# A two-layer diffusion backbone step with product-key experts: the gathers beside the latent tokens' dense work in another order

## The diff under test

Beside both latent steps the events stand at other pauses. No event is added or removed, and each kind keeps its own order. u16 to u19, which stood at the two "decay" and "seg" pauses, move to heads 2, 4 and 6 and to "wo"; later u events move back accordingly until "wq"; v12 to v15 move ahead, from "wo", the last "wq" and the first "choose" to head 7 and "wo". From ("choose", 0, 1) on both tables are the same.

```diff
--- before.py
+++ after.py
@@ -1735,15 +1735,14 @@
 
 BESIDE_LATENT = {
     ("in", 2): "u0 u1 u2", ("in", 3): "u3 u4 u5", ("in", 4): "u6 u7 u8 u9", "dt": "u10 u11", "conv": "u12 u13",
-    ("decay", 0): "u14 u15", ("seg", 0): "g0 u16 u17", ("decay", 1): "w0 s0 s1 u18", ("seg", 1): "u19 v0 v1",
-    ("head", 0): "v2", ("head", 1): "v3 v4", ("head", 2): "v5", ("head", 3): "s2 v6", ("head", 4): "v7",
-    ("head", 5): "v8 v9 s3", ("head", 6): "v10", ("head", 7): "v11", "wo": "v12 u20 u21",
-    ("mid", 0): "u22", ("mid", 1): "u23 u24", ("wq", 0): "u25 u26", ("wq", 1): "u27 u28", ("wq", 2): "u29 u30",
-    ("wq", 3): "u31 v13", ("ps", 0): "g1 v14", ("choose", 0, 0): "w1 s4 s5 v15", ("choose", 0, 1): "v16",
-    ("choose", 0, 2): "v17 v18", ("choose", 0, 3): "v19", ("choose", 0, 4): "v20", ("choose", 0, 5): "v21",
-    ("choose", 0, 6): "s6 v22", ("choose", 0, 7): "v23", ("ps", 1): "v24", ("choose", 1, 0): "s7 v25 v26",
-    ("choose", 1, 1): "v27", ("choose", 1, 2): "v28", ("choose", 1, 4): "v29", ("choose", 1, 5): "v30",
-    ("choose", 1, 6): "v31", ("exp", 1): "x0"}
+    ("decay", 0): "u14 u15", ("seg", 0): "g0", ("decay", 1): "w0 s0 s1", ("seg", 1): "v0 v1",
+    ("head", 0): "v2", ("head", 1): "v3 v4", ("head", 2): "v5 u16", ("head", 3): "s2 v6", ("head", 4): "v7 u17",
+    ("head", 5): "v8 v9 s3", ("head", 6): "v10 u18", ("head", 7): "v11 v12", "wo": "v13 v14 v15 u19",
+    ("mid", 0): "u20", ("mid", 1): "u21 u22", ("wq", 0): "u23 u24", ("wq", 1): "u25 u26 u27", ("wq", 2): "u28 u29",
+    ("wq", 3): "u30 u31", ("ps", 0): "g1", ("choose", 0, 0): "w1 s4 s5", ("choose", 0, 1): "v16", ("choose", 0, 2): "v17 v18",
+    ("choose", 0, 3): "v19", ("choose", 0, 4): "v20", ("choose", 0, 5): "v21", ("choose", 0, 6): "s6 v22",
+    ("choose", 0, 7): "v23", ("ps", 1): "v24", ("choose", 1, 0): "s7 v25 v26", ("choose", 1, 1): "v27",
+    ("choose", 1, 2): "v28", ("choose", 1, 4): "v29", ("choose", 1, 5): "v30", ("choose", 1, 6): "v31", ("exp", 1): "x0"}
 
 BESIDE_OPENING = {"h": "u0 u1", ("in", 0): "u2 u3 u4", ("in", 1): "u5", ("in", 2): "u6 u7", ("in", 3): "u8 u9", ("in", 4): "u10"}
 
```

## The program it belongs to

```python
def peer_ffn(h, lp):
    ...
    g = jax.nn.softmax(top_s, axis=-1).astype(h.dtype)
    ...
        act = jnp.einsum("td,thkd->thk", xb, u_tab[ib])
        return jnp.einsum("thk,thkd->td", jax.nn.gelu(act) * gb, v_tab[ib])

def trunk_layer(x, cond, lp, layer_idx, ctx_k, ctx_v, init_f, init_b, latent):
    ...
    x = x + g1 * mix
    x = x + g2 * peer_ffn(modulate(x, lp["norm2_w"], sh2, sc2), lp)
```

## The kernel as it stood

| | before |
|---|---|
| time, median of 3 runs | 2712.59 us (2704.92 to 2712.62) |
| the profiled execution: its time, its span | 2712.62 us, 2710.8 us |
| VectorE, GpSimd, TensorE busy | 1564.2, 1466.7, 1409.8 us |
| bytes moved by DMA, mean rate | 981.74 MB, 362 GB/s |
| chain that ended last | DMA 32%, PE 21%, DVE 20%, POOL 17%, issue 8% |

### Profiler output for the unedited kernel

One profiled execution on the slowest core, in us unless ns is written; L12 is line 12 of the kernel. 1 busy time (PEld: TensorE's weight loads), 2 busy tenths in 40 slices (PEclk: granted clock), 3 DMA queues, 4 the chain that ended last, 5 costly groups with the idle time before them and its releaser, 6 DMA issues.

```text
span 2710.8 us, 20662 instructions
## 1 busy us (share of the span) xinstructions
PE 1409.8 (52%) x6664; PEld 629.0 (23%) x6664; DVE 1564.2 (58%) x4154; ACT 246.5 (9%) x555; POOL 1466.7 (54%) x1540
## 2 busy tenths in 40 slices
PE   4778574687441645555235578468731133332354
PEld 1426152255000222124001135226400000000010
DVE  0225978476888455443971077747789755457411
ACT  1212021211000011101000012111100000000000
POOL 0000444654666656446667643455476777777772
PEclk7879686999765767778667788689865566666687
DMA  6644797899999999999999989889999999999997
GB/s 274 234 191 183 292 387 296 344 356 389 357 375 412 412 414 413 389 401 415 409 402 363 409 339 364 310 325 377 338 376 351 410 409 409 409 409 410 409 410 310
DMA packets 241466, 981.74 MB, mean 362 GB/s; under 512 B 26744, under 2 KB 29176, under 8 KB 231376
## 3 DMA queue, kind: packets, MB, share of 16 engines
q0 software_dynamic: 221184, 805.40, 75.9%
q1 hardware_dynamic: 20176, 175.02, 15.9%
HBM read 977.08 MB, written 3.24 MB: 362 GB/s over the span
## 4 chain that ended last, share of the span: by engine, by line
DMA 32%; PE 21%; DVE 20%; POOL 17%; issue 8%; ACT 2%; SPq 0%; POOLq 0%; DVEq 0%; ACTq 0%
DMA work<-peer_v_in,vidx 9%; DMA rows<-peer_v_in,vidx 9%; POOL rows L657 8%; DMA rows<-peer_u_in,idx 7%; POOL work L657 6%; PE acc L954 5%; DVE rows L1641 5%; DMA work<-peer_u_in,idx 3%; PE psum L914 3%; PE psum L903 3%; PE psum L718 3%; POOL wring L657 3%; DVE work L1251 2%; DVE work L1641 2%; DMA wring<-peer_u_in,idx 1%
## 5 line engine op out<-in xcount | busy, mean ns | idle before, releaser
L657 POOL DMA_INDIRECT rows<-peer_u_in,idx x496 | 469.6, 947 | 641.2 <-DVE idx L1336 291.7
L1641 DVE CUSTOM_DVE_ANT_0 rows<-rows,h_kept 128x1024 f32<-128x1024 f32 x496 | 587.6, 1219 | 241.6 <-DMA rows<-peer_u_in,idx 233.7
L657 POOL DMA_INDIRECT rows<-peer_v_in,vidx x454 | 439.0, 967 | 290.1 <-PE acc L954 125.0
L954 PE MATMUL acc<-rows,vw 128*32 128x512 f32 x1664 | 354.0, 859 | 406.1 <-DMA rows<-peer_v_in,vidx 307.8
L954 PE MATMUL acc<-work,vw 128*32 128x512 f32 x736 | 181.4, 910 | 318.7 <-DMA work<-peer_v_in,vidx 165.0
L1641 DVE CUSTOM_DVE_ANT_0 work<-work,h_kept 128x1024 f32<-128x1024 f32 x208 | 249.9, 1220 | 152.0 <-DMA work<-peer_u_in,idx 146.6
L657 POOL DMA_INDIRECT work<-peer_v_in,vidx x242 | 230.2, 951 | 147.8 <-issue 63.8
L657 POOL DMA_INDIRECT work<-peer_u_in,idx x208 | 196.3, 944 | 81.8 <-issue 57.4
L954 PEld LDWEIGHTS acc<-rows,vw 128*32 128x32 f32 x1664 | 69.3, 138 | 619.1 <-issue 602.1
L718 PE MATMUL psum<-wring,work 128*128 128x512 f32 (+1 forms) x464 | 185.1, 556 | 22.2 <-DMA wring<-w_in_in 19.2
L914 PE MATMUL psum<-work,wring 128*128 128x256 f32 (+1 forms) x960 | 168.9, 340 | 2.7 <-ACT work L995 2.7
(11 more groups left out here) (215 smaller groups left out, 1769.9 us busy)
## 6 DMA issues: line engine op xcount, KB each, us to landing
wring<-mod_w_in SPq DMA_DIRECT2D x21, 2048.0 KB, 10.4
wring<-w_in_in SPq DMA_DIRECT2D x18, 2048.0 KB, 11.3
wring<-peer_wq_in SPq DMA_DIRECT2D x15, 2048.0 KB, 10.5
wring<-w_out_in SPq DMA_DIRECT2D x7, 2048.0 KB, 9.8
rows<-peer_u_in,idx POOLq DMA_INDIRECT x496, 12.6
rows<-peer_v_in,vidx POOLq DMA_INDIRECT x454, 8.5
work<-mod_w_in SPq DMA_DIRECT2D x3, 2048.0 KB, 7.3
wring<-w_in_in SPq DMA_DIRECT2D x4, 1056.0 KB, 8.3
```

Source lines behind the costliest of these rows:

```text
L657: nc.gpsimd.indirect_dma_start(slots[slot_of[n]], None, table, bass.IndirectOffsetOnAxis(ap=at[:, col + r:col + r + 1], axis=0))\
L954: ins = mm(acc[half][QUAD * j:QUAD * (j + 1), :], w[:, at:at + QUAD], four[j][0][:, half * CHUNK:(half + 1) * CHUNK], start=(r == 0), stop ...
L1641: V.tensor_tensor_reduce(held, held, h_kept[:, :], 1.0, 0.0, ALU.mult, ALU.add, dots[:, dots_at(k, t) + r:dots_at(k, t) + r + 1]).then_inc ...
```

## Forecast, written ahead of the run

The prediction took VectorE to pace the scan and saturated gathers to bound what follows the step. Its terms, -18 + 11 + 6 - 5 = -6 us a step, -12 us for both, gave 2700 us, between 2680 and 2718.

## Timing with the edit

The kernel now needs 1.2% more time.

| | before | after |
|---|---|---|
| time, median of the runs on the same chips | 2712.06 us (2704.92 to 2712.62) | 2741.14 us (2739.89 to 2749.32) |
| the profiled execution: its time, its span | 2712.62 us, 2710.8 us | 2743.52 us, 2741.7 us |
| bytes moved, mean rate | 981.74 MB, 362 GB/s | 981.74 MB, 358 GB/s |

The kernel is slower: the ratio after to before is 1.0121 (95% interval 1.0098 to 1.0144). The work and the bytes are the same.

The account below looks back on a forecast made before the run.

Parts of the forecast that it names:

- The scan would give 18 us: Scan stage, paced by VectorE: taking u16 to u19 out, 4.5 us an event, shortens the chain by 18 us a step.
- The heads would take back 11 us: Heads: four events more, 20 us of transfers, about 9 us filling idle time and 11 us remaining, for a step.
- the sum of -6 us for a step: All stages of a latent step: -18 + 11 + 6 - 5 = -6 us, so -12 us for both steps.
- VectorE would have room for the dots in the heads: Heads: VectorE, busy for 10.22 of 25 us, has room for the dots of the moved u events.
- "wo" and "wq" would cost 6 us: "wo" and "wq": one event more each, in stretches already running at up to 1.03, estimated +6 us a step.
- "ps" and the first "choose" would give back 5 us: "ps" and first "choose": two events fewer, 10 us of transfers, half counted as gained, 5 us a step.
- The way in which it would end slower: Ring of ten, u and v mixed in heads: mutual waits, heads +20 us, "choose" gives nothing, about 2733 us; slower: chance 0.19.

## Review

### Why the prediction was wrong

The main cause first: the change took v events, each TensorE's products with four gathered rows, out of "ps" and the first "choose", where their rows cost nothing, and put them where they are paid in full. The first choose lasts as long as VectorE's own choice of experts, 47.7 to 48.0 us in every run, of which VectorE is busy for 46, whether 19 or 30 rows are issued in it. With v12 to v15 alone moved ahead, the kernel took 2735.88 us for 2707.11, a ratio of 1.0111 of the whole change's 1.0121. With v14 and v15 alone moved, to the last "wq", it took 2734.0 us for 2708.0, a ratio of 1.0100. In these two runs the first choose of layer 0 leaves 13.0 and 16.7 us more of its transfer time unused. In the changed kernel it has the largest share in layer 0, 10.1 of 20.9 us, and 5.8 of 15.1 in layer 1; "wo and mid" (5.4 and 5.6) and the scan (4.4 and 4.6) make up most of the rest, and no run isolates what these two add beside the first.

- **The scan would give 18 us.** It gave 22.3 us in layer 0 and 20.6 in layer 1: with four u events gone, each VectorE's dots with four gathered rows, VectorE is busy for 18.1 us less in it in layer 0, as forecast, and idle for 4.2 us less. This step was right. But it was not a gain: the scan also fetched only 11 rows instead of 30, because v0 to v2 held the ring of ten places, into which GpSimd fetches, until their weights were made, and GpSimd issued nothing for 22.5 us.
- **The heads would take back 11 us.** They took 40.1 and 37.4 us. This term was mis-sized most, and it turns the sign: with 40 in its place the sum of -6 us for a step becomes +23. The estimate counted four events, 16 rows, and let nearly half of them vanish in idle transfer time, read from one stretch of 25 us at 0.72. Over the whole of the heads the share was 0.89, which is 8.7 us idle in 79.4; after, 0.91 in 119.5, and 10.8 us idle. Nothing was filled. And the rows were 27 more in layer 0, as TensorE runs v13 to v15 ahead of wo's products and the rows that the scan no longer fetched came too: 1.55 us a row after, 1.59 before. Moving u16 to u19 alone shows an exchange: scan -22.0, heads +29.7, "wo" -5.2 us in layer 0, and +0.2% in all. Moving v12 to v15 alone lengthened the heads of layer 0 by 17.6 us, of which 3.7 us came back in "wq", 0.7 in "wo" and 3.4 in the second choose.
- **VectorE would have room for the dots in the heads.** It had. With the three dots there cut to 32 of 1024 columns, 12 us less of VectorE's work for a step, the changed kernel took 2743.53 us and no less.
- **"wo" and "wq" would cost 6 us.** They cost 1.0 and 5.2 us in layer 0, 0.8 and -1.0 us in layer 1. The size was right in layer 0 and too much in layer 1. That "wo" would stay near saturation was wrong: its transfers' share fell from 0.90 to 0.69.
- **"ps" and the first "choose" would give back 5 us.** They gave nothing, and this is where the reasoning failed. The prediction itself said that VectorE has its own work there, and still counted half of the removed transfers as gained. Work taken from under a stretch that another engine bounds gained nothing there, and it had to be paid where it went: the first choose took 47.9 us for 47.7, its transfers fell from 0.93 to 0.72, and in the run with two events moved to "wq" their eight rows lengthened that by 16.9 and 12.2 us in the two layers. That is more than their bytes, 10.2 us at the 1.28 us of a row in a saturated stretch; in layer 0 some 1.8 MB of other transfers came in as well. The two events were also what freed the ring: in the changed kernel TensorE idles 21.60 us until the weights for v16 are there, and GpSimd 19.05 us until v16 frees a place. Without these 5 us the sum would still have been -1 us; the loss needs the price where the events went as well, here in the heads.
- **The way in which it would end slower** was named with 2733 us: u and v rows mixed in the ring make each engine wait for the other, the heads take the full price and the choose gives nothing back. The choose gave nothing, and the heads took twice the price that was put on them. But the mixing was not the cause: moving the u events alone, which mixes them in the heads, gave 1.002, and moving the v events alone, which puts no further u event there, 1.0111. That 2733 lies near the measured 2741 is in part luck: its sum takes 8 us for "wo" and "wq" where the forecast takes 6, without a reason for either being the right one.

The Trainium skill's page "DMA: Bandwidth & Descriptors" (section "Anatomy of one DMA — SWDGE (gpsimd) path") fits one transfer of GpSimd's queue as about 2.0 us and bytes over 436 GB/s, of which the second part, for a row of 524,288 bytes, is 1.2 us (an estimate from that page). The saturated stretches of these traces, 409 to 418 GB/s or 1.25 to 1.28 us a row, come near that second part; the median from issue to landing was 10.1 us for v rows after, well above the fit's sum. In the heads the bytes of a row were not what counted: with 12 of the rows of a step cut to a quarter of their bytes the transfers' share fell from 0.91 to 0.81, the heads kept 119.7 us, and the kernel took 2739.58 us.

Some of the loss seems to be TensorE's: with all four of v12 to v15 moved ahead the kernel took 2735.88 us, and with their products cut to a sixteenth 2728.19 us on another chip (ratios 1.0111 and 1.0083, with intervals that overlap). TensorE's granted clock in the heads fell from 0.89 to 0.74 as a mean, but that is not the main cause: with the u events alone moved it was 0.80 in layer 0 at +0.2%, and with v14 and v15 alone moved to "wq" it stayed at 0.89 at 1.0100. What paces the rows in the heads, GpSimd's 1.24 us from issue to issue or the wait from a freed place to a landed row, no run separates; both stand on the chain that ended last, with 17.3% and 22.1% of the heads. That the scan's pause of 22.5 us would end with a larger ring was not tried.

### What to carry to other kernels

When prefetched work shares a ring with events at fixed points of a program, a long stretch that one engine bounds can be where others' work is free, as the 48 us of VectorE's choice were here: look for what it covers before moving anything out of it, and price what leaves it at the rate of the place it goes to, not at the bytes. Count how many events in a row cannot run until some other result is made; if they fill the ring, the gathers stop for as long as that result takes. And take idle shares over a whole stage, not from the one slice that looks emptiest.

### What had not been expected of the hardware

Twelve gathers of 128 rows cut from 4 KB to 1 KB a row left the heads as long as before (119.7 us for 119.5) although the DMA engines' share fell from 0.91 to 0.81; each was still issued by GpSimd in about 0.94 us, with 0.30 us to the next where a place was free. A full row at the saturated 409 GB/s takes 1.28 us, so the issue of 1.24 us and the transfer lie within 4% of each other in this kernel, and a saturated share of 1.01 does not tell which of the two is the limit.
